# A triangular inversion over 128 tokens, rewritten as two 64x64 inversions on quarters of the array and three small products

## The chip, the cores and the metric

The kernel runs on one core of one Trainium2 chip. The metric is the device time of one execution in microseconds (us), given as the median of several executions. The core has a matrix engine (PE, whose weight loads are shown as PEld), a vector engine (DVE), a scalar engine (ACT), a general engine (POOL) and a queue engine (SP); each works through its own instructions in order and waits for the others at semaphores.

## What is computed

The program is one layer of a decoder: 16 meta tokens and 1024 tokens of width 1024 go through a combined input projection, then through two token mixers (attention in a sliding window, and an RWKV-7 time mix), a merge of both, and a mixture of experts. The change lies in the time mix. Its core, for each of 8 heads with 64 channels, is a scan over the tokens:

```python
def step(S, inp):
    r_t, w_t, k_t, v_t, a_t, b_t = inp
    sa = jnp.einsum('bhij,bhj->bhi', S, a_t)
    S = S * w_t[:, :, None, :] + sa[..., None] * b_t[:, :, None, :] + v_t[..., None] * k_t[:, :, None, :]
    return S, jnp.einsum('bhij,bhj->bhi', S, r_t)
...
_, y = lax.scan(step, S0, (to_t(r), to_t(decay), to_t(k), to_t(v), to_t(-kk), to_t(kk * a)))
```

The kernel does not step token by token. It takes 128 tokens as a block. With A the strictly lower triangular 128x128 matrix of products between the (decayed) a and b vectors of the block's tokens, and W the part of the `sa` rows that comes from the state at the block's start and from the v and k terms, all 128 rows of `sa` are U = T W with T = (I - A)^-1, for each head. U then gives the block's outputs and the next state.

## The kernel before

The whole program is written for the engines by hand: each engine has its own list of instructions, in the order of the code, and `wait_ge` on semaphores ties the lists together. The stages run one after the other: norm and projection (`proj`), the mixing stage (`mix`), the merge (`merge`), routing, the experts, and the combination. Only `mix` and, through shared semaphores, `merge` are touched.

`mix` loops over `NBLK` = 9 blocks of 128 tokens (the first holds padding and the meta tokens). A block's attention and its time mix are interleaved in one `body` per engine, and parts of the next block's preparation (`prep`) are put into this block's gaps. Within `body`, in the order of PE's list:

- PE makes the products of the block's factors (L983, L985) for `mats`, which DVE copies under a mask (L793): `mats[:, h, 0, 0]` holds A transposed for head h. L997 makes A itself for the eight heads, and DVE masks it into the tile `A_m` (L799).
- The inverse is grown by doubling. `Tm` (tile `T_m`) holds T and `TT`, in the same tile, its transpose, both 128x128 for each of 8 heads; POOL's `unit` has filled them with the identity (L895). The masked update at level 1 is taken straight from A (DVE L807 into `Tm`, L810 into `TT`). Then come the passes `l`, six in number (three in block 0). A pass makes X1 = A T for each head (PE L1010, four heads a group, two groups), ACT copies it out of PSUM (L622), PE makes TT X1 = T A T (L1024), and DVE copies from it those entries which the level's mask allows into `Tm` (L824, `copy_predicated`): with the masks of `LEVELS` = 1, 2, 4, 8, 16, triangles of size 2, 4, 8, 16 and 32 are grown. `TT` is kept up by transposing `Tm` on PE (L1014, by a product with the identity) and copying it on ACT (L625).
- Passes 4 and 5 fill plain rectangles of 32 and 64 rows instead: L1027 makes the transposed product too, and ACT copies the rectangles (L654, L655).
- In the gaps of the passes PE is given other work in a fixed place: after pass 0 the low-rank products of the next block (L932), after pass 1 the products for W (L1040, L1042), after pass 2 the transposes of W (L1049), after pass 3 the sums of squares of the next block's keys (`key_sums`, L939), which DVE needs at L750, and after the last pass the transposes of their norms (`key_norms`, L945). DVE has the attention's maximum (reduction L814) between its updates for passes 0 and 1.
- U = T W is one product for each head (L1069), copied by ACT (L665). The state products (L1074 to L1084), the attention's transposes and products, and the output follow, and the last DVE operation of a block is L873.

`T_m` is also used for the transposed attention probabilities (`pT`), so that `unit` can refill it only when those products are done (semaphore `O`).

Each matrix product here is of float32 and shows in the trace as two instructions: eight products are 16 instructions.

## Time and profile before

| what | value |
|---|---|
| median of three executions | 1817.96 us (1815.2 to 1819.05) |
| the profiled execution's own time | 1824.95 us |
| its span, first to last instruction | 1822.1 us |
| mean granted clock of PE | 0.938 |
| PE busy | 1602.7 us (88% of the span) |
| PEld busy | 1252.2 us (69%) |
| DVE busy | 668.3 us (37%) |
| ACT busy | 607.0 us (33%) |
| POOL busy | 79.0 us (4%) |

The span is what the rows cover; the profiled execution's time lies 2.85 us above it. PE's share is a mean over stages that are very unlike: in the projection and with the experts PE is busy nearly all the time, and in the mixing stage the engines take turns. The granted clock is the share of PE's full speed that the chip allowed over a stretch; 1.00 is 2.4 GHz and 0.50 is 1.2 GHz. The columns of each view are named with its rows below.

### The profile page before, as it was taken

How to read it: one execution, taken by the hardware profiler on the slowest of the kernel's cores; microseconds unless marked ns; L12 is line 12 of the kernel's file. 1: busy time of each engine (PE TensorE's matmuls, PEld its weight loads, DVE VectorE, ACT ScalarE, POOL GpSimd, SP SyncE). 2: the span in 40 equal slices, each digit the busy share in tenths (PEclk: the TensorE clock that was granted, in tenths of full speed). 3: DMA queues.
4: the chain of work that ended last, by engine and by line, in shares of the span. 5: the costliest groups of instructions: out<-in, count | busy, mean ns of one | idle time of the engine just before them, and what ended most of it. 6: DMA issues, size and time to landing. Idle time of an engine off the chain costs nothing. (4 is left out here: it accounts for less than half of the span.)

```text
span 1822.1 us, 25656 instructions
## 1 busy us (share of the span) xinstructions
PE 1602.7 (88%) x9366; PEld 1252.2 (69%) x9366; DVE 668.3 (37%) x1388; ACT 607.0 (33%) x1279; POOL 79.0 (4%) x94
## 2 busy tenths in 40 slices
PE   3899999999478898898888887979975999999966
PEld 2899999999478787787787786855542444444432
DVE  3333332111355646546447435423442111111115
ACT  6211112111246475575565644002420111111114
POOL 0000000000000100101101100000010000000012
PEclk9899999999779899999999998989986999999988
DMA  3211112221104314224045303442347999999956
GB/s 118 65 46 46 46 52 69 92 92 69 62 1 118 90 27 117 61 55 117 25 92 121 88 1 110 145 156 101 142 171 299 395 360 366 370 365 369 368 214 248
DMA packets 230744, 266.43 MB, mean 146 GB/s; under 512 B 147360, under 2 KB 193056, under 8 KB 217392
## 3 DMA queue, kind: packets, MB, share of 16 engines
q1 hardware_dynamic: 226096, 249.12, 41.4%
q0 software_dynamic: 4608, 16.78, 2.3%
q8 instruction: 24, 0.39, 0.1%
q14 instruction: 16, 0.13, 0.0%
HBM read 186.19 MB, written 79.69 MB: 146 GB/s over the span
## 5 line engine op out<-in xcount | busy, mean ns | idle before, releaser
L343 PE MATMUL proj_ps<-xh,wh 128*128 128x348 f32 x864 | 279.2, 323 | 8.1 <-DVE wl L392 8.1
L343 PE MATMUL proj_ps<-xh,wl 128*128 128x348 f32 x864 | 278.7, 323 | 0.0
L343 PE MATMUL proj_ps<-xl,wh 128*128 128x348 f32 x864 | 278.2, 322 | 0.0
L1674 PE MATMUL hh_ps<-w_gu,xT 128*128 128x512 f32 x512 | 228.6, 600 | 3.0 <-DMA w_gu<-in_e_up 3.0
L1674 PEld LDWEIGHTS hh_ps<-w_gu,xT 128*128 128x128 f32 x512 | 96.3, 193 | 112.7 <-issue 109.2
L343 PEld LDWEIGHTS proj_ps<-xh,wh 128*128 128x128 f32 x864 | 162.9, 189 | 8.5 <-DVE wl L392 8.5
L343 PEld LDWEIGHTS proj_ps<-xl,wh 128*128 128x128 f32 x864 | 163.3, 189 | 0.0
L343 PEld LDWEIGHTS proj_ps<-xh,wl 128*128 128x128 f32 x864 | 163.0, 189 | 0.0
L1010 PE MATMUL mix_ps<-T_m,mats 128*128 128x128 f32 x816 | 124.5, 304 | 38.3 <-DVE T_m L807 26.4
L392 DVE TENSOR_TENSOR wl<-w_in_sb,wh 128x1024 fp32r<-128x1024 f32 x36 | 44.0, 1226 | 298.0 <-ACT wh L354 298.0
L1010 PEld LDWEIGHTS mix_ps<-T_m,mats 128*128 128x128 f32 x816 | 111.0, 213 | 46.2 <-DVE T_m L807 21.6
L1472 PE MATMUL h_ps<-wout,ms 128*128 128x512 f32 x256 | 115.0, 604 | 9.7 <-DMA aside<-in_c_aside 9.7
L1691 PE MATMUL y_ps<-w_dn,hT 128*128 128x512 f32 x256 | 115.2, 593 | 1.2 <-DVE y L1815 1.2
L622 ACT ACTIVATE X_m<-mix_ps 128x512 f32<-128x512 f32 x102 | 62.3, 611 | 103.8 <-PE mix_ps L1010 103.1
L1024 PE MATMUL mix_ps<-X_m,T_m 128*128 128x128 f32 x688 | 93.6, 289 | 3.0 <-ACT T_m L625 3.0
L1472 PEld LDWEIGHTS h_ps<-wout,ms 128*128 128x128 f32 x256 | 48.4, 194 | 66.0 <-issue 55.9
L1024 PEld LDWEIGHTS mix_ps<-X_m,T_m 128*128 128x128 f32 x688 | 88.3, 202 | 5.8 <-ACT T_m L625 4.9
L360 ACT ACTIVATE raw<-proj_ps 128x1044 f32<-128x1044 f32 x20 | 20.9, 1044 | 194.1 <-PE proj_ps L343 194.1
L1805 DVE SCALAR_TENSOR_TENSOR sg_e<-sg_e,hh_ps 128x256 f32<-128x256 f32 x32 | 13.5, 421 | 195.5 <-ACT sg_e L1736 195.4
L1736 ACT ACTIVATE sg_e<-hh_ps 128x256 f32<-128x256 f32 x32 | 12.3, 384 | 214.2 <-PE hh_ps L1674 214.2
L1691 PEld LDWEIGHTS y_ps<-w_dn,hT 128*128 128x128 f32 x256 | 46.3, 191 | 47.8 <-issue 47.8
L1815 DVE COPY y<-y_ps 128x512 f32<-128x512 f32 x64 | 41.2, 686 | 98.0 <-PE y_ps L1691 98.0
(311 smaller groups left out, 2418.2 us busy)
## 6 DMA issues: line engine op xcount, KB each, us to landing
w_gu<-in_e_gate SPq DMA_DIRECT2D x32, 1024.0 KB, 6.8
w_gu<-in_e_up SPq DMA_DIRECT2D x32, 1024.0 KB, 9.6
w_dn<-in_e_down SPq DMA_DIRECT2D x32, 1024.0 KB, 12.1
x_slots<-cT SPq DMA_DIRECT2D x48, 512.0 KB, 6.6
w_in_sb<-in_w_in SPq DMA_DIRECT2D x36, 512.0 KB, 3.9
xr<-x_slots SPq DMA_DIRECT2D x32, 512.0 KB, 13.2
y_rows<-y SPq DMA_DIRECT2D x32, 512.0 KB, 12.6
bias<-in_c_bias SPq DMA_DIRECT2D x8, 1088.0 KB, 5.9
```

What stands on the lines that cost most here:

```text
L343: last = pe.matmul(ps[:, u, g, 0:GROUP], a[:, u, k], b[:, k, cols], start=(k == 0 and a is wh and b is xh), stop=(k == KD - 1 and b is xl))
L360: act.activation(raw[:, u, 1:1 + TG].rearrange("p (g j) -> p g j", g=NGROUPS), ps[:, u, :, 0:GROUP], ACT.Copy).then_inc(ev, 1)
L392: v.tensor_tensor(wl[:, u], w[:, u], wh[:, u].bitcast(F32), ALU.subtract).then_inc(wl_done, 1)
L622: act.activation(X1[:, hs], wide_ps(3 + g), ACT.Copy).then_inc(s["x1c"], 1)
L1010: last = pe.matmul(wide_ps(3 + g)[:, h % 4], mats[:, h, 0, 0], Tm[:, h], start=True, stop=True)
L1024: last = pe.matmul(wide_ps(5 + g)[:, h % 4], TT[:, h], X1[:, h], start=True, stop=True)
L1472: last = pe.matmul(ps_h[u][:, hf * 512:hf * 512 + 512], ms[:, u, k], wout[:, k, hf * 512:hf * 512 + 512], start=(k == 0), stop=(k == KD - 1))
L1674: last = pe.matmul(ps_h[:, u % 2].rearrange("p a f -> p (a f)"), xT[:, u % 2, k], w[:, u, :, k], start=(k == 0), stop=(k == KD - 1))
L1691: last = pe.matmul(ps_y[:, c], hT[:, u % 2, k], wd[:, u, k, c], start=(k == 0), stop=(k == FK - 1))
L1736: act.activation(sg[:, u % 2], ps_h[:, u % 2, 0], ACT.Tanh, scale=0.5).then_inc(th, 1)
L1805: v.scalar_tensor_tensor(sg[:, u % 2], sg[:, u % 2], 1.0, ps_h[:, u % 2, 0], ALU.add, ALU.mult).then_inc(own, 1)
L1815: v.tensor_copy(y[:, u % 2, c], ps_y[:, c]).then_inc(ye, 1)
```

## The change

In a lower triangular matrix of 128 rows the two 64x64 blocks on the diagonal can be inverted without the block below them. The changed kernel does only this with the doubling: for each head two 64x64 inverses T11 and T22 are kept, in compact tiles. With A21 the lower left block of A, U is then found in three dependent steps: U1 = T11 W1, W2 + A21 U1, and U2 = T22 (W2 + A21 U1).

- `Tm` and `TT` become `[P, PAIRS, 2, HD]`, half as large: token half b lies on partitions 64b to 64b + 63, and each head's block is 64 columns. The attention's `pT` gets a tile of its own. `TF` is a new tile for the finished, transposed inverses. The identity for 64 rows, `id64`, is loaded once at the stage's start; the masks `lev` are 64 columns wide.
- The passes are five (three in block 0, as before). Each product is 64x64x64. It is issued for the two heads of a pair and the two halves in turn, so that successive products lie on different quarters of the array: `quarters` yields the pair, the rows' half b and the columns' half.
- A pass has, for each token half g: eight heads' X1 (PE L1044), the transposes of `Tm` (four, each for a pair of heads, L1048), ACT's copies (L649, L652), eight heads' T A T (L1059), and DVE's masked update from two PSUM banks (L838).
- Pass 0 takes its level-1 update straight from PSUM: A and its transpose are made on PE (new L1021, L1026) as 64x64 blocks; DVE's mask of A (L799) is gone, and the four operations of L807 and L810 become two (L821, L824).
- The last pass (rectangles of 32) makes the transposed product, and DVE's update (L842) goes into `TF`. `final_turns` (PE L1036) has put the transposed inverse that the passes before have reached into PSUM, and ACT copies it to `TF` (L634).
- The last doubling (level 64) is gone. The three steps for U are groups of eight 64x64 products (L1093), each group in two parts of four heads, with ACT's copy of U1, DVE's addition to W2 (L859) and ACT's copy of U2 between them (L684).
- POOL's `unit` waits for U and stands ahead of its bonus terms; before it waited for the output products and stood behind them.
- `merge` reuses the projection's semaphores, with their counts as offsets.

The core of the diff (the remainder are counts of semaphore marks, tile declarations and the merge's offsets; `apart` is one increment of a semaphore that no engine waits for here):

```diff
+        def half(b):
+
+            return slice(HD * b, HD * b + HD)
+
+        def quarters(*halves):
+
+            for pr in range(PAIRS):
+                for e in range(2):
+                    for k, b in enumerate(halves):
+                        f = (e + k) % 2
+                        yield pr, b, f, half(b), half(f)
...
-                for g in range(2):
-                    hs = slice(4 * g, 4 * g + 4)
-                    v.wait_ge(s["mmA"], 2 * i + g + 1)
-                    link.add(v.tensor_tensor(A[:, g:HEADS:2], wide_ps(5 + g), lower[:, :].unsqueeze(1).broadcast_to([P, 4, P]), ALU.mult))
-                v.wait_ge(s["msk"], HEADS * i + HEADS)
+                mask = lambda n, parts: lev[:, n].unsqueeze(1).broadcast_to([P, parts, HD])
+                mask4 = lambda n, rows: lev[rows, n].unsqueeze(1).unsqueeze(1).broadcast_to([rows.stop - rows.start, PAIRS, 2, HD])
                 v.wait_ge(s["unit"], 2 * i + 2)
-                link.join()
-                mask = lambda l, tr: lev[:, l, tr].unsqueeze(1).broadcast_to([P, 4, P])
+                v.wait_ge(s["mmA"], 2 * i + 1)
                 apart(v)
-                for g in range(2):
-                    hs = slice(4 * g, 4 * g + 4)
-                    v.copy_predicated(Tm[:, hs], mask(0, 0), A[:, hs]).then_inc(s["tup"], 1)
-                for g in range(2):
-                    hs = slice(4 * g, 4 * g + 4)
-                    v.copy_predicated(TT[:, hs], mask(0, 1), mats[:, hs, 0, 0]).then_inc(s["tup"], 1)
+                v.copy_predicated(Tm[:, :, :, :], mask4(0, slice(0, P)), split_ps(slice(0, P))).then_inc(s["tup"], 1)
+                v.wait_ge(s["mmA"], 2 * i + 2)
+                apart(v)
+                v.copy_predicated(TT[:, :, :, :].rearrange("p a b c -> p (a b) c"), mask(len(LEVELS), HEADS), bank[1][:, :].rearrange("p (h c) -> p h c", c=HD)).then_inc(s["tup"], 1)
...
+                        if l < PASSES:
+                            apart(v)
+                            v.copy_predicated(Tm[half(g)], mask4(l, half(g)), split_ps(half(g))).then_inc(s["tup"], 1)
+                        else:
+                            v.wait_ge(s["x1c"], marks(m, 0, 0, 2))
+                            apart(v)
+                            v.copy_predicated(TF[half(g)].rearrange("p (a e) c -> p a e c", e=2), mask4(len(LEVELS) + 1, half(g)), split_ps(half(g))).then_inc(s["tinit"], 1)
...
+                v.wait_ge(s["Wc"], 2 * i + 2)
+                for g in range(2):
+                    v.wait_ge(s["U"], 6 * i + 2 + g + 1)
+                    w2 = W[HD:P, 4 * g:4 * g + 4]
+                    v.tensor_tensor(w2, w2, bank[5 + g][HD:P, 0:4 * HD].rearrange("p (h k) -> p h k", k=HD), ALU.add).then_inc(s["Xs"], 1)
...
+                for part, sides in enumerate(((3, 4), (7, 2))):
+                    for g in range(2):
+                        act.wait_ge(s["U"], 6 * i + 4 * part + g + 1)
+                        act.activation(U[HD * part:HD * part + HD, 4 * g:4 * g + 4].rearrange("p h k -> p (h k)"),
+                                       bank[sides[g]][HD * part:HD * part + HD, 0:4 * HD], ACT.Copy).then_inc(s["Uc"], 1)
...
+                apart(pe)
+                for pr, b, e, rb, re in quarters(0, 1):
+                    last = pe.matmul(bank[5 + e][rb, of_pair(pr)], ar[re, pr, 0, rb], bt[re, pr, rb], start=True, stop=True)
+                last.then_inc(s["mmA"], 1)
+                pe.wait_ge(s["tok"], 4 * i + 4)
+                apart(pe)
+                for pr, b, e, rb, re in quarters(0, 1):
+                    last = pe.matmul(bank[1][re, P * pr + HD * b:P * pr + HD * b + HD], bt[re, pr, rb], ar[re, pr, 0, rb], start=True, stop=True)
+                last.then_inc(s["mmA"], 1)
 
                 pe.wait_ge(s["msk"], HEADS * i + HEADS)
+
+                def final_turns():
+                    pe.wait_ge(s["tup"], updates(m) + (2 * PASSES_0 if first else 2 * (PASSES - 1)) + 2)
+                    pe.wait_ge(s["Wc"], 2 * i + 2)
+                    apart(pe)
+                    for pr, b, e, rb, re in quarters(0, 1):
+                        last = pe.matmul(bank[1][rb, P * pr + HD * e:P * pr + HD * e + HD], Tm[rb, pr, e], id64[rb, :], start=True, stop=True)
+                    last.then_inc(s["x1"], 1)
+
                 for l in range(PASSES_0 if first else PASSES):
                     for g in range(2):
-                        hs = range(4 * g, 4 * g + 4)
-                        if l < PASSES - 1:
-                            pe.wait_ge(s["tup"], updates(m) + (g + 1 if l == 0 else 4 + 2 * (l - 1) + g + 1))
-                        else:
-                            pe.wait_ge(s["tinit"], 10 * m + 4 * g + 4)
-                        for h in hs:
-                            last = pe.matmul(wide_ps(3 + g)[:, h % 4], mats[:, h, 0, 0], Tm[:, h], start=True, stop=True)
+                        pe.wait_ge(s["tup"], updates(m) + (1 if l == 0 else 2 + 2 * (l - 1) + g + 1))
+                        apart(pe)
+                        for pr, b, e, rb, re in quarters(g):
+                            last = pe.matmul(bank[3 + b][re, of_pair(pr)], mats[rb, 2 * pr + e, 0, 0, rb], Tm[rb, pr, e], start=True, stop=True)
                         last.then_inc(s["x1"], 1)
-                        if l in TURNED:
-                            for h in hs:
-                                last = pe.transpose(wide_ps(7 if g == 0 else 2)[:, h % 4], Tm[:, h], ident[:, :])
+                        if l > 0:
+                            for pr in range(PAIRS):
+                                last = pe.transpose(bank[7 if g == 0 else 2][:, of_pair(pr)], Tm[half(g), pr].rearrange("p e c -> p (e c)"), id64[half(g), :])
                             last.then_inc(s["x1"], 1)
+                    if l == PASSES - 1:
+                        final_turns()
                     for g in range(2):
-                        hs = range(4 * g, 4 * g + 4)
-                        pe.wait_ge(s["x1c"], firsts(m, l, g, 1))
+                        pe.wait_ge(s["x1c"], marks(m, l, g, 1 if l > 0 else 0))
                         if l == 0:
-                            pe.wait_ge(s["tup"], updates(m) + g + 3)
-
-                        if l < PASSES - 1:
-                            for h in hs:
-                                last = pe.matmul(wide_ps(5 + g)[:, h % 4], TT[:, h], X1[:, h], start=True, stop=True)
-                        if l >= PASSES - 2:
-                            for h in hs:
-                                last = pe.matmul(wide_ps(7 if g == 0 else 2)[:, h % 4], X1[:, h], TT[:, h], start=True, stop=True)
+                            pe.wait_ge(s["tup"], updates(m) + 2)
+                        apart(pe)
+                        for pr, b, e, rb, re in quarters(g):
+                            x, y = (TT, X1) if l < PASSES - 1 else (X1, TT)
+                            last = pe.matmul(bank[5 + e][rb, of_pair(pr)], x[re, pr, b], y[re, pr, b], start=True, stop=True)
                         last.then_inc(s["yy"], 1)
...
+                def small(n, rows_in, rows_out, g, left, right):
+                    for h in range(4 * g, 4 * g + 4):
+                        last = pe.matmul(bank[n][rows_out, HD * (h % 4):HD * (h % 4) + HD], left(h), right(h), start=True, stop=True)
+                    last.then_inc(s["U"], 1)
+
+                upper_rows, lower_rows = slice(0, HD), slice(HD, P)
+                for g in range(2):
+                    pe.wait_ge(*((s["x1c"], marks(-1, 0, 0, 2)) if first else (s["tinit"], 2 * m + 1)))
+                    apart(pe)
+                    small(3 + g, upper_rows, upper_rows, g, lambda h: TF[upper_rows, h], lambda h: W[upper_rows, h])
                 if prep:
                     key_norms(i + 1)
-
-                pe.wait_ge(s["Wc"], 2 * i + 2)
-                if first:
-                    pe.wait_ge(s["x1c"], 4 * PASSES_0)
-                else:
-                    pe.wait_ge(s["tinit"], 10 * m + 10)
-                for h in range(HEADS):
-                    last = pe.matmul(bank[1][:, HD * h:HD * h + HD], TT[:, h], W[:, h], start=True, stop=True)
-                last.then_inc(s["U"], 1)
-                pe.wait_ge(s["Uc"], i + 1)
+                for g in range(2):
+                    pe.wait_ge(s["Uc"], 4 * i + g + 1)
+                    if not first:
+                        pe.wait_ge(s["tinit"], 2 * m + 2)
+                    apart(pe)
+                    small(5 + g, upper_rows, lower_rows, g, lambda h: mats[upper_rows, h, 0, 0, lower_rows], lambda h: U[upper_rows, h])
+                for g in range(2):
+                    pe.wait_ge(s["Xs"], 2 * i + g + 1)
+                    apart(pe)
+                    small(7 if g == 0 else 2, lower_rows, lower_rows, g, lambda h: TF[lower_rows, h], lambda h: W[lower_rows, h])
```

How the rows stand, engine by engine, in the last of the nine blocks (which prepares no further block, so that the key sums and the low-rank products are missing from it; in the other blocks they stand where the list above puts them). A row names the line, the operation, the tile written and the tiles read, and how many such instructions follow each other.

PE from pass 4 to the first state product L1074, before (X1 lies in `X_m`, A transposed in `mats`, W in `A_m`):

```order
L1010 MATMUL mix_ps<-T_m,mats 128x128 x4
L1014 MATMUL mix_ps<-ident,T_m 128x128 x4
L1010 MATMUL mix_ps<-T_m,mats 128x128 x4
L1014 MATMUL mix_ps<-ident,T_m 128x128 x4
L1024 MATMUL mix_ps<-X_m,T_m 128x128 x4
L1027 MATMUL mix_ps<-T_m,X_m 128x128 x4
L1024 MATMUL mix_ps<-X_m,T_m 128x128 x4
L1027 MATMUL mix_ps<-T_m,X_m 128x128 x4
L1010 MATMUL mix_ps<-T_m,mats 128x128 x8
L1027 MATMUL mix_ps<-T_m,X_m 128x128 x8
L1069 MATMUL mix_ps<-A_m,T_m 128x64 x8
L1074 MATMUL mix_ps<-ar,S_m 64x128 x8
```

and with the change, where L1036 is `final_turns`, `X_m` still holds X1, and W and U lie in `A_m`:

```order
L1044 MATMUL mix_ps<-T_m,mats 64x64 x8
L1048 MATMUL mix_ps<-id,T_m 128x64 x4
L1044 MATMUL mix_ps<-T_m,mats 64x64 x8
L1048 MATMUL mix_ps<-id,T_m 128x64 x4
L1036 MATMUL mix_ps<-id,T_m 64x64 x16
L1059 MATMUL mix_ps<-TT_m,X_m 64x64 x16
L1093 MATMUL mix_ps<-A_m,TF_m 64x64 x8
L1093 MATMUL mix_ps<-A_m,mats 64x64 x8
L1093 MATMUL mix_ps<-A_m,TF_m 64x64 x8
L1116 MATMUL mix_ps<-ar,S_m 64x128 x8
```

What moved: pass 5, the last doubling (one row of L1010 and one of L1027), is gone, and the one row of L1069 has become three of L1093, each of which waits for what ACT or DVE made of the one before; pass 4 has one round of products behind its transposes where it had two, and the turning products L1036 in addition.

DVE from the end of the masked copies of `mats` (L793) to the updates, before:

```order
L799 TENSOR_TENSOR A_m<-mix_ps,lower 128x4x128 x2
L807 COPY_PREDICATED T_m<-lev,A_m 128x512 x2
L810 COPY_PREDICATED T_m<-lev,mats 128x512 x2
L814 TENSOR_REDUCE st<-lg 128x8
L815 TENSOR_TENSOR st<-st,sink 128x8
L816 TENSOR_SCALAR st<-st 128x8
L817 TENSOR_TENSOR st<-sink,st 128x8
L824 COPY_PREDICATED T_m<-lev,mix_ps 128x512 x4
```

and with the change, down to the additions for U:

```order
L821 COPY_PREDICATED T_m<-lev,mix_ps 128x512
L824 COPY_PREDICATED TT_m<-lev,mix_ps 128x512
L828 TENSOR_REDUCE st<-lg 128x8
L829 TENSOR_TENSOR st<-st,sink 128x8
L830 TENSOR_SCALAR st<-st 128x8
L831 TENSOR_TENSOR st<-sink,st 128x8
L838 COPY_PREDICATED T_m<-lev,mix_ps 64x512 x4
L851 TENSOR_TENSOR st<-st 128x8
L852 RECIPROCAL st<-st 128x8
L838 COPY_PREDICATED T_m<-lev,mix_ps 64x512 x4
L842 COPY_PREDICATED TF_m<-lev,mix_ps 64x512 x2
L859 TENSOR_TENSOR A_m<-A_m,mix_ps 64x256 x2
```

What moved: the two operations L799 are gone, the four masked copies at level 1 have become two (L821, L824), which read PSUM; the updates L838 write one token half (64 partitions) each, two more go into `TF_m` (L842), and two additions on `A_m` (L859) stand behind them, ahead of everything that DVE does for the block's end.

## Rows read from the trace of the kernel before

**Rows 1.** One line's instructions: durations (ns), first and last start (us), forms.
```profile
L873 DVE TENSOR_TENSOR cT<-X_m,mix_ps x8: 686/688/689, 615.8 to 1109.9; 128x512 f32 x7, 128x512 f32<-128x512 f32 x1
```

**Rows 2.** Timeline of PE: start, us, line, out<-in, weights, moving, count, [idle before].
```profile
771.80 3.42 PE L1010 MATMUL mix_ps<-T_m,mats 128*128 128x128 f32 x16 [2.90 <-DVE T_m L807]
...
778.16 1.16 PE L1010 MATMUL mix_ps<-T_m,mats 128*128 128x128 f32 x8
779.15 0.60 PE L1014 MATMUL mix_ps<-ident,T_m 128*128 128x128 f32 x4
...
783.52 1.09 PE L1040 MATMUL mix_ps<-ar,S_m 64*64 64x128 f32 x16
784.54 1.09 PE L1042 MATMUL mix_ps<-mats,rvtok 128*64 128x128 f32 x16
785.57 1.16 PE L1010 MATMUL mix_ps<-T_m,mats 128*128 128x128 f32 x8
...
795.22 0.95 PE L939 MATMUL mix_ps<-headones,kp 128*128 128x2 f32 x8
797.39 1.16 PE L1010 MATMUL mix_ps<-T_m,mats 128*128 128x128 f32 x8 [1.23 <-DVE T_m L824]
...
799.03 1.91 PE L1010 MATMUL mix_ps<-T_m,mats 128*128 128x128 f32 x8
...
805.60 2.33 PE L1010 MATMUL mix_ps<-T_m,mats 128*128 128x128 f32 x16
...
810.24 2.00 PE L1069 MATMUL mix_ps<-A_m,T_m 128*128 128x64 f32 x16
813.01 1.09 PE L1074 MATMUL mix_ps<-ar,S_m 64*64 64x128 f32 x16 [0.78 <-ACT A_m L665]
```

**Rows 3.** Timeline of DVE in the same block.
```profile
769.58 1.28 DVE L799 TENSOR_TENSOR A_m<-mix_ps,lower 128x512 f32<-128x512 f32 x2
...
773.47 2.40 DVE L814 TENSOR_REDUCE st<-lg 128x8 f32<-128x2176 f32 x1
...
776.69 1.33 DVE L824 COPY_PREDICATED T_m<-lev,mix_ps 128x512 f32<-128x512 uint8 x2 [0.35 <-DVE st L817]
...
796.21 0.17 DVE L750 TENSOR_SCALAR st<-mix_ps 128x8 f32<-128x8 f32 x1 [4.93 <-PE mix_ps L939]
...
796.62 1.33 DVE L824 COPY_PREDICATED T_m<-lev,mix_ps 128x512 f32<-128x512 uint8 x2
```

**Rows 4.** Stretches: length, busy us (count) of each engine, granted clock, DMA, GB/s.
```profile
770.00:772.00 2.00, 0.20 (x1) 0.20 (x2) 1.84 (x4) 0.00 (x0) 0.00 (x0) 0.82 1.00 222
798.00:800.00 2.00, 2.00 (x14) 2.00 (x14) 0.00 (x0) 1.19 (x2) 0.00 (x0) 0.65 0.00 0
812.00:814.00 2.00, 1.22 (x19) 0.97 (x17) 1.83 (x5) 1.73 (x4) 0.00 (x0) 1.00 0.00 0
1106.00:1108.00 2.00, 1.93 (x16) 0.89 (x12) 0.03 (x1) 0.69 (x2) 0.00 (x0) 1.00 0.00 0
1108.00:1110.00 2.00, 0.00 (x0) 0.00 (x0) 1.93 (x6) 0.07 (x1) 0.00 (x0) 0.80 0.00 0
```

**Rows 5.** Timeline of PE in block 0, in this block, in the last block.
```profile
541.78 0.49 PE L1083 MATMUL mix_ps<-A_m,btok 128*64 128x64 f32 x4 [0.78 <-ACT A_m L665]
...
543.30 0.48 PE L1084 MATMUL mix_ps<-rvtok,ktok 128*64 128x64 f32 x4
...
815.83 0.28 PE L1083 MATMUL mix_ps<-A_m,btok 128*64 128x64 f32 x3
...
816.71 0.28 PE L1084 MATMUL mix_ps<-rvtok,ktok 128*64 128x64 f32 x3
...
1091.90 1.78 PE L1074 MATMUL mix_ps<-ar,S_m 64*64 64x128 f32 x16 [0.78 <-ACT A_m L665]
...
1106.27 1.08 PE L1128 MATMUL mix_ps<-pTm,vtok 16*64 16x256 f32 x8
```

**Rows 6.** Timeline of ACT in the same block.
```profile
808.86 0.38 ACT L655 ACTIVATE T_m<-mix_ps 64x256 f32<-64x256 f32 x1 [0.30 <-PE mix_ps L1027]
```

125 lines of the change are left out of this document (58 added, 67 removed).

## The prediction

> **What bounds the kernel now.** I read the span first, then the granted clock by stretches, then one block of the mixing stage engine by engine. Nine blocks run there one after the other. The last DVE operation of a block (L873) starts eight times between 615.8 and 1109.9 us [rows 1], so a block takes (1109.9 - 615.8) / 7 = 70.6 us, and only this stage is touched. Inside a block the engines wait for each other in turn, and the stretch that the change rewrites is the triangular inversion: from the first product of pass 0 at 771.80 to the state products at 813.01 on PE [rows 2], 41.2 us. By passes this is 6.4 (771.80 to 778.16), 7.4, 11.8 for two passes, 8.2, then 4.6 for the last doubling (805.60 to 810.24) and 2.8 for U. Most of it is PE itself: four heads' products, eight instructions, take 1.16 at a time. Three other things set the end at places: DVE's masking ahead of pass 0 (L799, 1.28), its reduction after it (L814, 2.40), and its wait of 4.93 for the key sums ahead of the fourth update (L750) [rows 3]. ACT's copies lie mostly beside PE.
>
> The clock matters as much. The first products of pass 0 take 3.42 us for 16 instructions, and the eight at 799.03 take 1.91 where the eight at 797.39 take 1.16 [rows 2]: at those places the granted clock is 0.50, 1.2 GHz. It fell at 771, with PE idle for 2.90 us ahead of pass 0 [rows 2] and busy 0.20 of the 2 us from 770, and at 798 after the wait for the key sums [rows 4].
>
> **The change part by part.** Prices first, at full and at half clock.
> A product of 64x64 tiles, alternating between two places of the array: 32 such instructions (128x64 weights, 64 columns) start from 815.83 to 816.71 at full clock and from 541.78 to 543.30 at half [rows 5], so 0.030 and 0.054 apart. One half's group of 16 takes 0.49 or 0.87, and the last needs 0.22 or 0.32 to land. Four transposes keep their 128 weight columns: 0.60 for four with 0.27 of landing [rows 2], so 0.44; at half clock I take about twice that, 0.85. A change of tile shape is not free: L1040's sixteen start at 783.52, end 1.09 later, and L1042 starts at 784.54, 0.20 after L1040's last start, where starts lie 0.054 apart [rows 2]: 0.15 more. The old passes have no such change inside, the new ones four. A masked update on DVE still has 512 elements on each partition, so still 0.73 (two take 1.33 [rows 3]; I count 0.13 as what the second overlaps with the first); an ACT copy of 256 elements is 0.38 [rows 6].
>
> A bare pass is then four groups, two times four transposes and four shape changes, and the turn from the last product to the next pass (landing; 0.04 to reach DVE, as the key sums at 795.22 [rows 2] end 0.04 before L750 starts; 0.73 of update; less the second half's group beside it): at full clock 1.96 + 0.88 + 0.60 + 0.50 = 3.9; at half 3.48 + 1.70 + 0.60 + 0.22 = 6.0.
> Pass 0 has no transposes, but 16 low-rank products (about 1.0 as L1040's, 2.0 at half) and at full clock DVE's work between its updates: 0.60 for the second half's mask, 2.40 for the reduction, 0.82 from its end (775.87) to L824 (776.69) [rows 3] and 0.73 make 4.6; at half PE's 3.48 + 2.0 = 5.5.
> Pass 1 carries the 32 products of L1040 and L1042 (783.52 to 785.57, 2.05; 4.1 at half), partly beside the turn: 5.5 and 9.9.
> Pass 2 carries four transposes: 4.4 and 6.9.
> Pass 3 ends with the key sums (0.95 [rows 2]; 1.75 at half), and DVE's 0.41 (796.21 to 796.62 ahead of the update [rows 3]) and 0.73 behind them: 5.5 and 9.1.
> Pass 4 has 16 turning products (32 instructions, 0.95; 1.75): 4.9 and 7.8.
> The old last doubling and U, 7.4, become three dependent products. Their groups of eight sit on one place each, so nothing alternates: 0.48 or 0.87 a group. The chain is two groups, copy 0.38, group, add 0.42, group, copy 0.38, with landings: 4.1, or 4.3 with the key transposes that stand between on PE; at half clock 5.9, or 7.0 with them.
> Sums: 29.2 at full clock, 46.2 at half, against 41.2.
>
> Around this: pass 0 starts 1.4 earlier in both cases, since L799's two operations (1.28) and a wait go and the 64x64 products of A need no mask of their own. The tail after U is unchanged at full clock. At half, L1074 takes 1.78 instead of 1.09 (1091.90 [rows 5] and 813.01 [rows 2]) and the products behind it start slow too: I take 1.7, with 0.7 and 2.4 as ends.
> At nothing I cost: POOL's identity copies, half as long and moved ahead of its bonus terms, because they are needed only by the next block's first update; one more small load at the stage's start, beside a shorter mask load; the semaphores shared with the merging stage. DVE's two adds stand ahead of the next block's factors, which PE's state products cover to within 0.5 us; that goes into the range.
> So a block changes by 29.2 - 41.2 - 1.4 = -13.4 at full clock, and by 46.2 - 41.2 - 1.4 + 1.7 = +5.3 at half.
>
> **Which clock.** In the new passes PE streams some 2.9 of each 4 to 5.5 us even at full clock, two of four array places at a time, and waits several times a pass for ACT or DVE. No stretch of the old block that stayed at full speed was as thin for as long: the thinnest is 812 to 814 with 1.22 of 2 us busy, a single gap between dense stretches. And at the end of the last block PE was busy 1.93 of 2 us from 1106 to 1108, half of it with products on 16 rows and 64 columns, and the clock fell to half already within 1108 to 1110 [rows 4, 5]: products that use a small part of the array seem to hold the clock up less than their busy time says. So I take half clock from pass 0 to U as the likeliest. Eight blocks at +5.3 are +42, and block 0, with three passes, about +1.
>
> The profiled execution took 1824.95 us (span 1822.1), 0.4% above the median 1817.96. The sum is 1824.95 + 43 = 1868; against the median 1861.
>
> The Trainium skill, "TensorEngine Tiling (Array Packing)", Key Properties, states that changing the tiling mode drains TensorE. The row agrees in kind, with 0.20 from start to start; a drain to the end of the landing (0.275) would cost 0.07 more for each of 16 changes in a block, 1.1 us, and the sum would be 1870 instead of 1861.
>
> **Rivals.**
> The clock stays full: the gaps of a pass are about 1 us each, shorter than the 2.9 us ahead of pass 0. Then 8 x -13.4 = -107, 1711. Against it stand the rows at 798 and 1108 [rows 4].
> The clock comes back in part, for instance with the 128x64 products of pass 1 or the whole-array transposes: half the stretch at each level gives (5.3 - 13.4) / 2 = -4.0 a block, -32, 1786. This is the one on the other side that I take most seriously. Break-even lies at 13.4 / 18.7 = 72% of the stretch at half clock; below that share the kernel is faster.
> The 64x64 products do not run beside each other: 64 of them in a pass would cost 0.027 more each at full clock, 8.6 in five passes, leaving -4.8 a block, 1780; at half clock twice that, +17.3 on 5.3 a block, 1999. L1040, on two corners, has its starts 0.054 apart with 128 columns [rows 2], half of what L1010 needs on the whole array (1.16 for eight, the last landing in 0.27: 0.13): they do run in pairs.
>
> **How the numbers follow.** Half clock throughout 0.50, partly 0.35, full 0.13, no overlap 0.02. The likeliest gives 1861; its own range is 1835 to 1890, from +2 a block (the tail at its low end, waits that overlap better) to +9 (shape changes and tail at their high ends). The range for 8 in 10 leaves out the full clock: low 1760, where the partial case has its better end (a third of the stretch at half clock, -13.4 + 6.2 = -7.2 a block), high 1890. About 0.2% is what a measurement of this kernel can tell from no change. Of the first case 0.47 lie slower, 0.02 the same and 0.01 faster; of the second 0.31 faster, 0.02 the same and 0.02 slower; the third is faster, the last split. Together 0.46 faster, 0.05 the same, 0.49 slower.
>
> **What would show it.** The granted clock between pass 0 and U: near 0.50 from end to end in the forecast, near 1.00 in the first rival, both in turn in the second. Small products 0.03 or 0.054 apart; bare passes near 6 us or near 4; the key-sum wait of DVE still there; pass 0 starting about 1.4 us sooner after the masks. I am wrong if the small products keep 0.030 through passes 1 to 4, or if passes stay at 4 to 5.6 us at whatever clock.

## The result, and the profile after

The changed kernel takes 1759.2 us (median of four executions, 1757.85 to 1764.77), the kernel before 1816.9: a ratio of 0.9688, 95% interval 0.9664 to 0.9712. It is 3.1% faster. The forecast was 1861 and slower, and the range's low end was 1760. The profiled execution took 1764.77 us, its span is 1762.8, 59.3 less than before, and the mean granted clock went from 0.938 to 0.920. Ratios in this document leave out single executions that fell in a slower state (one of the four with idle products on a quarter, two of the kernel before); the medians count them.

The last DVE operation of a block is now L896:

```profile
L896 DVE TENSOR_TENSOR cT<-X_m,mix_ps x8: 687/689/689, 605.7 to 1052.0; 128x512 f32 x7, 128x512 f32<-128x512 f32 x1
```

It answers to [rows 1]: (1052.0 - 605.7) / 7 = 63.8 us a block where it was 70.6. Now one block on PE, in the same view as [rows 2], with L1044 as the first products of a pass, L1048 its transposes, L1072 half of the products for W, L962 the key sums, L1093 the products for U and L1116 the first state product:

```profile
736.00 2.19 PE L982 MATMUL mix_ps<-kb,qs 64*128 64x272 f32 x8 [4.54 <-issue]
738.11 1.11 PE L990 MATMUL mix_ps<-ident,rv 128*128 128x128 f32 x4
...
748.99 0.98 PE L1044 MATMUL mix_ps<-T_m,mats 64*64 64x64 f32 x32 [0.88 <-DVE T_m L821]
...
753.42 0.68 PE L1044 MATMUL mix_ps<-T_m,mats 64*64 64x64 f32 x16 [1.03 <-DVE T_m L838]
754.03 0.46 PE L1048 MATMUL mix_ps<-id,T_m 64*128 64x64 f32 x4
...
756.97 1.91 PE L1072 MATMUL mix_ps<-ar,S_m 64*64 64x128 f32 x14
...
759.84 0.68 PE L1044 MATMUL mix_ps<-T_m,mats 64*64 64x64 f32 x16
...
763.67 0.68 PE L1044 MATMUL mix_ps<-T_m,mats 64*64 64x64 f32 x16
...
766.92 1.05 PE L962 MATMUL mix_ps<-headones,kp 128*128 128x2 f32 x8
769.28 1.12 PE L1044 MATMUL mix_ps<-T_m,mats 64*64 64x64 f32 x16 [1.31 <-DVE T_m L838]
...
770.94 1.12 PE L1044 MATMUL mix_ps<-T_m,mats 64*64 64x64 f32 x16
...
776.54 1.11 PE L1093 MATMUL mix_ps<-A_m,TF_m 64*64 64x64 f32 x16 [0.62 <-DVE TF_m L842]
...
781.13 1.09 PE L1116 MATMUL mix_ps<-ar,S_m 64*64 64x128 f32 x16 [0.56 <-ACT A_m L684]
```

The inversion, from pass 0 at 748.99 to L1116 at 781.13, takes 32.1 us where it took 41.2. By the starts of L1044 in the rows the passes take 4.4, 6.4, 3.8, 5.6 and 7.3, and U 4.6. Which of them suffer is told by the clock, in the same view as [rows 4]:

```profile
752.00:754.00 2.00, 0.97 (x24) 0.77 (x20) 1.63 (x4) 1.58 (x7) 0.00 (x0) 1.00 0.99 220
756.00:758.00 2.00, 2.00 (x40) 2.00 (x38) 1.93 (x6) 2.00 (x10) 0.00 (x0) 0.50 0.97 218
764.00:766.00 2.00, 2.00 (x47) 1.73 (x44) 0.17 (x1) 1.76 (x5) 0.00 (x0) 1.00 0.97 221
768.00:770.00 2.00, 0.72 (x14) 0.75 (x16) 1.81 (x4) 0.40 (x2) 0.00 (x0) 0.76 0.00 0
770.00:772.00 2.00, 2.00 (x29) 1.65 (x25) 0.00 (x0) 0.77 (x2) 0.00 (x0) 0.50 0.03 8
776.00:778.00 2.00, 1.46 (x20) 1.42 (x20) 1.13 (x2) 1.84 (x4) 0.00 (x0) 1.00 0.00 0
```

The clock falls after the thin stretch 752 to 754, during pass 1, and again after the wait for the key sums at 768, for most of pass 4, and it is back at 776. In between it is 1.00. Over the whole inversion it is this (the second row; the first is the same stretch in the loop's first round; below it the stretch of before):

```profile
549.59:587.13 37.54, 32.43 (x496) 28.73 (x497) 18.33 (x37) 21.35 (x63) 0.38 (x1) 0.70 0.47 106
748.99:781.13 32.14, 28.12 (x496) 24.90 (x497) 17.88 (x36) 21.65 (x63) 0.39 (x1) 0.84 0.53 119
```

```profile
771.80:813.01 41.21, 38.73 (x320) 36.84 (x321) 18.08 (x38) 27.55 (x71) 0.00 (x0) 0.92 0.33 74
```

A mean of 0.84 means that 2 x 0.16 of 32.14, or 10.3 us, ran at half clock: a third, not all. The wait for the key sums is still there on DVE, in the view of [rows 3]:

```profile
733.50 0.69 DVE L896 TENSOR_TENSOR cT<-X_m,mix_ps 128x512 f32 x1
...
768.01 0.17 DVE L770 TENSOR_SCALAR st<-mix_ps 128x8 f32<-128x8 f32 x1 [3.84 <-PE mix_ps L962]
...
768.42 1.47 DVE L838 COPY_PREDICATED T_m<-lev,mix_ps 64x512 f32<-64x512 uint8 x2
...
778.89 0.89 DVE L859 TENSOR_TENSOR A_m<-A_m,mix_ps 64x256 f32<-64x256 f32 x2 [1.73 <-PE mix_ps L1093]
```

One thing in the PE rows has no counterpart before: 4.54 us of idle time ahead of L982 at 736.00, with "issue" as its reason, which means that PE waited for nothing that the profile shows. L990 is the first product that waits for L896, and it starts 738.11 - 733.50 = 4.6 us after that. Before, L967 (the same product) started 0.84 after L873:

```profile
758.63 0.69 DVE L873 TENSOR_TENSOR cT<-X_m,mix_ps 128x512 f32 x1
```

```profile
759.47 0.63 PE L967 MATMUL mix_ps<-ident,rv 128*128 128x128 f32 x4 [2.02 <-DVE cT L873]
```

PE's loop over seven blocks ends with a branch back to its start. The view of that line gives count and min/median/max of its duration in ns, after and before (PEldq is PE's sequencer):

```profile
L1182 PEldq COMPARE_BRANCH  x7: 83/3552/3644, 601.1 to 988.5; - x7
```

```profile
L1140 PEldq COMPARE_BRANCH  x7: 76/208/220, 611.0 to 1037.7; - x7
```

Six returns take some 3.55 us where they took 0.21 (the seventh leaves the loop). The list of DMA queues has a line for instructions (packets, MB, share); it was 24 packets before, and is now:

```profile
q8 instruction: 83, 1.36, 0.3%
```

These packets of 16 KB now come all through the loop, nine in a round, where before none came between the loop's first round and its end. In the round shown, the branch stands from 728.95 to 732.44 while PE finishes what it had; then PE's list stands still a second time, until 735.89. A packet comes in each of the two waits (from 729.97 and from 733.20).

So a round of the loop, taken between the starts of the last DVE operation in the fourth of these blocks, goes from 71.6 to 64.9 us by these parts: inversion -9.1; from the products of A to pass 0 -1.5; start of the block +3.8; from the first state product to the block's end nothing (17.24 us where it was 17.23). Six such rounds are 39 of the 59.3 us; the last block, with no return ahead of it, gives 8.3, the first block 5.7, the loop's first round 2.7, and some 3 lie ahead of these blocks and behind them.

### The profile page after: what moved, and what is told of

It is laid out like the page before. It is cut to its first block and busy times, and to the rows that moved or that the text cites. A ratio compares the mean times of both kernels' runs of the same rounds, so it can differ in the third digit from the quotient of the medians.

```text
span 1762.8 us, 29839 instructions
## 1 busy us (share of the span) xinstructions
PE 1534.3 (87%) x11358; PEld 1166.5 (66%) x11358; DVE 668.8 (38%) x1386; ACT 560.2 (32%) x1217; POOL 71.6 (4%) x94
## 5 line engine op out<-in xcount | busy, mean ns | idle before, releaser
L1044 PE MATMUL mix_ps<-T_m,mats 64*64 64x64 f32 x1376 | 62.2, 241 | 26.7 <-DVE T_m L838 16.7
L363 ACT ACTIVATE raw<-proj_ps 128x1044 f32<-128x1044 f32 x20 | 20.9, 1044 | 194.8 <-PE proj_ps L346 194.8
L1044 PEld LDWEIGHTS mix_ps<-T_m,mats 64*64 64x64 f32 x1376 | 51.5, 150 | 35.2 <-issue 32.4
L368 ACT ACTIVATE raw<-proj_ps 128x1044 f32<-128x1044 f32 x16 | 16.7, 1044 | 141.9 <-PE proj_ps L346 141.9
L838 DVE COPY_PREDICATED T_m<-lev,mix_ps 64x512 f32<-64x512 uint8 x70 | 50.8, 725 | 28.0 <-PE mix_ps L1059 24.0
L1246 PE MATMUL mrg_ps<-ah,wh_m 128*128 128x512 f32 x128 | 50.6, 395 | 9.6 <-DVE al L1279 9.6
```

The lines of the kernel that those rows point to most:

```text
L363: act.activation(raw[:, u, 1:1 + TG].rearrange("p (g j) -> p g j", g=NGROUPS), ps[:, u, :, 0:GROUP], ACT.Copy).then_inc(ev, 1)
L368: act.activation(raw[:, u, 1:1 + TG].rearrange("p (g j) -> p g j", g=NGROUPS), ps[:, u, :, 0:GROUP], ACT.Tanh, scale=0.5).then_inc(ev, 1)
L838: v.copy_predicated(Tm[half(g)], mask4(l, half(g)), split_ps(half(g))).then_inc(s["tup"], 1)
L1044: last = pe.matmul(bank[3 + b][re, of_pair(pr)], mats[rb, 2 * pr + e, 0, 0, rb], Tm[rb, pr, e], start=True, stop=True)
L1246: last = pe.matmul(ps[:, b], x[:, j % 2, k], y[:, k, rows], start=(k == b * K2 and x is wh and y is ah), stop=(k == (b + 1) * K2 - 1 and y ...
```

## The experiments

Two questions were open: why the block's start became late, and whether the clock fell because PE stood idle or because small products do not hold it up.

**The loop written out**, for the changed kernel and for the one before:

```diff
-            with pe.Fori(1, NBLK - 1) as i:
+            for i in range(1, NBLK - 1):
                 body(i)
```

> The changed kernel with PE's loop over seven blocks written out seven times, nothing else altered. Theory 1 (PE's loop no longer fits what the core keeps of instructions, so that each return to its start waits for instruction packets): in the changed kernel's trace the loop's branch takes 3.55 us where before it took 0.21, and the first products of a block start 4.4 us after the last DVE operation of the block before it, where it was 0.83. Written out there is no branch: that distance goes back to about 0.8 to 1, in six places, and the time falls by 20 to 25 us from 1759, to about 1737 (1733 to 1742). Theory 2 (PE is late at a block's start for another reason, such as ACT's or DVE's work, or instructions come too slowly wherever the boundary is): the distance stays at 4 us or comes back elsewhere, 1759 within 4.

> The kernel before with PE's loop written out in the same way. Theory 1: its loop returns took 0.21 us each, so there is nothing to gain: 1817 within 4, though instruction packets now arrive all through the mixing stage, where there were none inside the loop. Rival (writing a loop out is worth something by itself, since PE's register arithmetic goes): the time falls by about as much as in the changed kernel, 10 to 25 us.

Measured: 1752.3 us, ratio 0.9642 (0.9588 to 0.9696); for the kernel before 1823.0, ratio 1.0008 (0.9988 to 1.0029). In the changed kernel the distance from L896 to the first product that waits for it is 0.83 in all seven places, so the late start did come from the loop. But the time fell less than forecast: its inversions took 31.2 to 37.6 us from round to round, since the clock fell at other places too. The longest is that of the second round. Its clock fell in pass 2, 1.6 us after PE had stood idle for "issue":

```profile
622.08 0.97 PE L1059 MATMUL mix_ps<-X_m,TT_m 64*64 64x64 f32 x30 [0.75 <-issue]
```

```profile
608.77:646.32 37.55, 32.23 (x497) 28.61 (x497) 18.38 (x37) 21.39 (x63) 0.39 (x1) 0.70 0.46 104
```

This idle time ends 2.4 us after an instruction packet begins (619.7). The changed kernel has the same in its loop's first round, which is the one with a mean clock of 0.70: 0.66 us of "issue" in pass 2, 2.3 after a packet, and the clock falls 1.2 us later. In rounds without packets pass 2 has no such wait. So instructions on their way can open gaps of their own; this is read from the times, and no run tested it alone.

**Idle products in PE's gaps**, whole-array ones and ones on a quarter, ahead of passes 0, 1 and 4:

```diff
+            def warm(n):
+                for _ in range(n):
+                    pe.matmul(bank[3][:, 256:384], ident[:, :], ident[:, :], start=True, stop=True)
...
+                warm(3)
...
                             low_rank(i + 1)
+                        warm(4)
...
+                    if l == 3:
+                        warm(5)
```

> The changed kernel with idle products added on PE, whole-array ones of 128x128 by 128 columns whose result nobody reads: three ahead of pass 0, four ahead of pass 1, five ahead of pass 4, each 0.26 us at full clock, at the places where PE stands idle 0.88, 1.03 and 1.31 us. Theory A (the granted clock falls inside the inversion because of PE's idle gaps there): the clock stays at 1.00 from pass 0 to U, pass 1 shrinks from 6.4 to about 5.5 and pass 4 from 7.3 to about 5, so about 3 us a block less, 8 blocks: about 1737 (1732 to 1746). Theory B (the many small products themselves do not hold the clock, gaps or not): the clock still falls in passes 1 to 4, and the time is 1759 to 1767.

> The same places filled for about as long, but with products on one quarter of the array: 64x64 weights by 128 columns, twice as many. Theory A (idle gaps alone decide): as with the whole-array products, 1732 to 1746 and a granted clock of 1.00 through the inversion. Theory C (products on a quarter of the array do less for the clock than their busy time says, which the prediction leaned on): the clock falls in pass 1 and pass 4 as without them, 1757 to 1767.

Measured: 1726.4 us, ratio 0.9485 (0.9436 to 0.9533), and 1736.1, ratio 0.9535 (0.9459 to 0.9611). With the whole-array products the inversion of the loop's later rounds has the clock at 1.00 throughout:

```profile
731.72:760.67 28.95, 26.33 (x515) 23.31 (x515) 17.73 (x36) 20.99 (x63) 0.39 (x1) 1.00 0.54 120
```

```profile
731.72 0.97 PE L1051 MATMUL mix_ps<-T_m,mats 64*64 64x64 f32 x32
...
735.07 1.16 PE L954 MATMUL mix_ps<-ident 128*128 128x128 f32 x8
736.16 0.68 PE L1051 MATMUL mix_ps<-T_m,mats 64*64 64x64 f32 x16
...
741.30 0.68 PE L1051 MATMUL mix_ps<-T_m,mats 64*64 64x64 f32 x16
...
745.67 0.68 PE L1051 MATMUL mix_ps<-T_m,mats 64*64 64x64 f32 x16
...
749.83 1.36 PE L954 MATMUL mix_ps<-ident 128*128 128x128 f32 x10
751.28 0.68 PE L1051 MATMUL mix_ps<-T_m,mats 64*64 64x64 f32 x16
...
756.09 1.11 PE L1103 MATMUL mix_ps<-A_m,TF_m 64*64 64x64 f32 x16 [0.89 <-DVE TF_m L842]
...
760.67 1.09 PE L1126 MATMUL mix_ps<-ar,S_m 64*64 64x128 f32 x16 [0.56 <-ACT A_m L684]
```

L954 are the idle products. Ahead of pass 4 they end where pass 4 begins anyway: from the key sums to pass 4 it is 2.36 us (748.92 to 751.28), as without them (766.92 to 769.28). Pass 1 now takes 5.1 instead of 6.4 and pass 4 4.8 instead of 7.3. The first round is the exception (37.25 us at 0.77): its clock falls after 1.75 us of "issue" in pass 2, 2.3 us after a packet. With the products on a quarter five of the loop's seven inversions are at 1.00 too, and longer by what the fillers themselves delay:

```profile
732.48:763.03 30.55, 28.02 (x536) 25.26 (x535) 17.50 (x35) 21.20 (x63) 0.39 (x1) 1.00 0.50 112
```

In the other two, the second and third rounds, the mean is 0.90. In the second the clock fell at pass 4, although PE had been busy for 2.00 of each 2 us from 622 on:

```profile
628.00:630.00 2.00, 2.00 (x22) 2.00 (x22) 1.75 (x4) 0.32 (x2) 0.00 (x0) 0.99 0.00 0
630.00:632.00 2.00, 2.00 (x27) 1.76 (x25) 0.00 (x0) 0.53 (x2) 0.00 (x0) 0.50 0.00 0
```

Theory A, the idle gaps, holds for most rounds. In this kernel, the one with whole-array products and the one with products at every gap (below), the clock stays at 1.00 in 17 of the 20 loop inversions that have the gaps filled and no such wait for "issue"; without idle products it fell in every one. Theory C falls as the rule, but the three others (two here, one with whole-array products at every gap) have no idle time above 0.6 us in the inversion ahead of the fall, and what pulled the clock down in them stays open.

A by-product contradicted the obvious reading of the first experiment. The loop of the kernel with whole-array products is longer than the changed kernel's by twelve products and an increment, and still its returns are short and the instruction packets are gone:

```profile
L1192 PEldq COMPARE_BRANCH  x7: 76/208/220, 600.4 to 947.5; - x7
```

```profile
q8 instruction: 30, 0.49, 0.1%
```

**The loop moved, or made longer.** 29 increments of the semaphore that no engine waits for, ahead of the loop; or 49 of them in it:

```diff
+            for _ in range(29):
+                apart(pe)
             with pe.Fori(1, NBLK - 1) as i:
```

> The changed kernel with 29 semaphore increments (of the counter that nobody waits for) on PE between the first block and its loop; the loop itself is untouched. The kernel with whole-array idle products has a longer loop than the changed kernel, and yet its loop returns took 0.21 us and no instruction packets came inside the loop. Theory P (where the loop lies among PE's instructions decides whether its start is still there at the return; that kernel moved it by about this much): the seven returns take 0.2 us, no instruction packets between the loop's second round and its end, and the distance from the last DVE operation to the next block's first products is 0.83; about 20 us less than 1759, 1739 (1733 to 1752, since the granted clock may fall at other places). Theory S (what is inside the loop decides): returns of 3.5 us as in the changed kernel, 1759 within 5.

> The changed kernel with 49 semaphore increments on PE inside the loop, at the three places where the idle products stood (16, 16 and 17 of them, ahead of passes 0, 1 and 4), and none ahead of the loop: about the length that the whole-array idle products gave the loop. Theory P: the loop's start is where it was, so the returns still take 3.5 us, and the time is 1759 to 1766. Theory S: the returns take 0.2 us and the time falls to about 1739. The increments occupy PE's list for about 0.8 us at each place, where PE stands idle anyway, and are no products: by the theory that idle gaps pull the clock down the granted clock falls in passes 1 and 4 as in the changed kernel.

Measured: 1732.3 us, ratio 0.9503 (0.9442 to 0.9564), against 1791.2, ratio 0.9840 (0.9810 to 0.9869). The branch in the two:

```profile
L1184 PEldq COMPARE_BRANCH  x7: 83/215/220, 598.9 to 956.0; - x7
```

```profile
L1188 PEldq COMPARE_BRANCH  x7: 83/3577/3688, 598.3 to 1015.0; - x7
```

Moving the loop by 29 instructions takes the late start away; making it longer by about as much as the idle products did takes nothing away. So what is inside the loop does not decide, and its place in PE's list does: theory P. It is not the whole rule, as one kernel below has short returns and a long one at one and the same place. Of the 29.8 us between the spans of the two profiled executions (1762.8 and 1733.0), 22 are the six late starts, and 6 are the loop's inversions, which spent less time at half clock. The time of the longer loop was misjudged: the increments come 0.15 us apart, not 0.05, and delay PE by up to 2 us at a place (from the products of A to pass 0 it is 4.5 us instead of 2.5), and the loop's inversions are longer, 33.7 to 37.7 us.

**The order of the small products**, with the four pairs of heads one after the other on the same quarter:

```diff
-            for pr in range(PAIRS):
-                for e in range(2):
-                    for k, b in enumerate(halves):
-                        f = (e + k) % 2
+            for e in range(2):
+                for k, b in enumerate(halves):
+                    f = (e + k) % 2
+                    for pr in range(PAIRS):
                         yield pr, b, f, half(b), half(f)
```

> The changed kernel with the small products in another order: the four pairs of heads follow each other on the same quarter of the array, and only then comes the next quarter; the same products, none left out. If products overlap only with those on another quarter (the prediction's small-product price of 0.030 us rests on that, against 0.054 one behind the other), each of the 416 product instructions of a block's inversion (64 for A twice, 64 in each of five passes less the last one's turns, 32 turning ones) costs up to 0.024 more; about two thirds of that is on the path: 6 us a block, about 1759 + 50 = 1809 (1785 to 1830). If the order does not matter, 1759 within 5.

Measured: 1816.6 us, ratio 0.9976 (0.9961 to 0.9991). Without idle products nearly the whole gain hangs on this order. In pass 0 the 32 instructions take 1.5 us where they took 0.98, both at full clock:

```profile
766.25 1.49 PE L1044 MATMUL mix_ps<-T_m,mats 64*64 64x64 f32 x32
767.83 1.51 PE L1059 MATMUL mix_ps<-X_m,TT_m 64*64 64x64 f32 x32
```

The stretches of this kernel (the inversion, then two of 2 us in the middle of U):

```profile
766.25:804.69 38.44, 35.51 (x499) 32.36 (x498) 18.60 (x37) 22.04 (x63) 0.39 (x1) 0.78 0.43 97
798.00:800.00 2.00, 2.00 (x18) 1.88 (x17) 0.34 (x1) 0.81 (x3) 0.00 (x0) 0.50 0.00 0
800.00:802.00 2.00, 2.00 (x17) 1.67 (x16) 0.38 (x1) 0.00 (x0) 0.00 (x0) 0.50 0.00 0
```

PE is busy for all of 798 to 802, with products for U on a single quarter and four whole-array transposes, and the clock stays at 0.50, so idle gaps alone do not explain why it stays down here. That called for the same order with the idle products.

> The small products in the order that keeps to one quarter for four pairs, with the whole-array idle products ahead of passes 0, 1 and 4 in addition. Without them that order left PE busy 1.87 to 2.00 of each 2 us from 796 to 804 in the trace and the granted clock at 0.50 all that while, where idle gaps cannot be the reason. Theory A (gaps alone decide): with the gaps filled the clock is at 1.00 through the inversion as in the paired kernel with idle products, and the stretch from pass 0 to the state products, 38.4 us with 16.7 at half clock, falls to about 33; the time from 1817 to about 1760, or 1740 if the loop's returns are short as well (they were in the paired kernel with the same additions). Theory D (how little of the array is at work counts beside the gaps): the clock still falls to half in part of each inversion, 5 us or more of it, and the stretch stays above 34.5.

Measured: 1759.0 us, ratio 0.9663 (0.9628 to 0.9697).

```profile
742.37:774.98 32.61, 31.20 (x515) 28.34 (x515) 17.64 (x36) 21.59 (x63) 0.39 (x1) 1.00 0.43 96
```

With the gaps filled the clock does not fall, and the inversion takes 32.6 as theory A said. So the gaps make it fall; that in the unfilled kernel it stays down through busy products on single quarters is a second thing, and what brings it back was not settled. At full clock on both sides the order is worth 32.6 - 28.95 = 3.7 us in the inversion. Of the 57 us that the other order cost without idle products (1816.6 against 1759.2) 33 are left with them (1759.0 against 1726.4); the others went with the clock.

**What the change is worth at equal clock.** The kernel before and the changed one, both with idle products at every gap, those at a block's end among them:

> The kernel with whole-array idle products in the inversion, with nine more behind each block's last transposes (where PE waits some 2.6 us for the next block) and thirteen in the first block ahead of the key transposes (an idle 3.4 us). Theory A (idle gaps decide the clock): the stretch of 3.4 us at half clock at each block's first products goes, 8.3 to 7.1 us there, and so does the half clock of the first loop round (its inversion took 37.3 us instead of 29.0): 6 times 1.2 and 8, so 15 us less than the 1726 of that kernel, 1711 (1706 to 1720); the returns of the loop may become slow again (20 us more) if its new place in the list is a bad one. Rival (the clock at a block's first products falls for another reason): 1726 within 4.

> The kernel before with whole-array idle products where PE stands idle: seven ahead of pass 0 (its gap is 2.9 us), five ahead of pass 4 (behind the key sums), nine at each block's end, thirteen in the first block ahead of the key transposes. It says what the change is worth when the clock is at 1.00 on both sides: the changed kernel with such products took 1716. Theory (a half-clock stretch costs about 0.4 us for each of its microseconds, and the rest is the work itself): the old inversion, 6.3 of 41.2 us at half clock, falls to about 38.5, and the first products of a block from 8.3 to 7.1; 8 times 3.9, so 1817 - 31 = 1786 (1778 to 1795), and the change is worth 70 us at equal clock. Rival (most of the changed kernel's gain with idle products is the idle products', not the change's): below 1760.

Measured: 1716.1 us, ratio 0.9430 (0.9393 to 0.9468), the fastest version of all; and 1796.6, ratio 0.9902 (0.9875 to 0.9930). In the first of the two kernels the first round's inversion is at 1.00 and takes 29.16, and the wait for "issue" in it is gone as well. One of its six returns still took 3.48 us, and nine packets came around it; the other five took 0.22, at the same place in the list. The old inversion at full clock takes what was forecast, 38.5:

```profile
758.66:797.18 38.52, 36.78 (x331) 34.93 (x331) 18.13 (x38) 27.44 (x71) 0.00 (x0) 1.00 0.39 87
```

Its rounds are 4 us shorter; that the median gained less than forecast is in part because the forecast's clock was that of one profiled execution, which took 1824.95 us where the median of before is 1817. The two kernels with idle products at every gap stand at 0.9430 / 0.9902 = 0.952. The change is worth more than the first comparison shows; part of it was lost to the clock and to the loop's returns.

| kernel | us | ratio to before, 95% |
|---|---|---|
| changed | 1759.2 | 0.9688 (0.9664 to 0.9712) |
| changed, loop moved by 29 instructions | 1732.3 | 0.9503 (0.9442 to 0.9564) |
| changed, idle products at three places | 1726.4 | 0.9485 (0.9436 to 0.9533) |
| changed, idle products at every gap | 1716.1 | 0.9430 (0.9393 to 0.9468) |
| before, idle products at every gap | 1796.6 | 0.9902 (0.9875 to 0.9930) |

## Why the prediction was wrong

**Which clock: the step that failed.** The prediction took half clock from pass 0 to U as the likeliest. It was at half for 10.3 of 32.1 us in most rounds. The argument was that the new passes are thin, and that small products hold the clock up less than their busy time says; filling the gaps, with small products too, kept the clock up in 17 of 20 inversions, so it was mostly gaps that pulled it down, and in most rounds it fell at two places only: after the thin stretch beside the reduction, and after the wait for the key sums. Both stood in [rows 3]. The row from 1108 to 1110 [rows 4], taken as a sign that products on a small part of the array hold the clock less, has PE busy 0.00: PE stood idle there after four whole-array transposes (to 1107.93 in the trace), so that row shows a gap and not thin work. The argument was not all wrong: three inversions lost the clock with PE busy, and what those have in common is not known.

**The two sums held, the one at half clock by an estimate only.** At full clock the prediction had 29.2 for the inversion; the kernel with idle products takes 28.95, with 4.4, 5.1, 4.4, 5.6, 4.8 and 4.6 for the five passes and U where the working had 4.6, 5.5, 4.4, 5.5, 4.9 and 4.3. At half clock it had 46.2. No round was at half throughout, but the first loop round had a mean of 0.70, so 22.5 of 37.54 us at half: (37.54 - 28.95) / 22.5 is 0.38 us for each at half clock, and 28.95 / (1 - 0.38) gives 46.7, an estimate from these two rows. By the same price 10.3 us at half clock cost 3.9; it was 32.1 - 28.95 = 3.2.

**The second rival was the right one**, with its better end: a third at half, -7.2 a block, 1760. That the time came out so near to it is in part luck. The inversion and what lies ahead of it gained 9.07 + 1.46 = 10.5 a block, more than its 7.2, and the late start took 3.8 back. The 7.2 had been read off a straight line between the two sums, 29.2 + 17.0 / 3 = 34.9 for the inversion, as if a third of the time were a third of the work: at half clock less is done in that time, and 28.95 + 10.3 x 0.38 = 32.9 is the better line.

**The loop's returns are missing from the prediction.** No term, rival or bound speaks of instructions, although the change adds product instructions to each round on PE (in the inversion 496 where there were 320, by the counts of the stretches above). The six late starts cost 3.5 to 3.9 us each (4.33 to 4.77 from L896 to L990, where it was 0.83), 22 in all. The kernel with the loop moved shows about the time without them, 1732, below the range. The Trainium skill, "Runtime: NRT & Kernel Launch", section "Instruction fetch mechanics", states that instructions are fetched in blocks of 16 KiB (256 of them), and that a taken branch to a target outside the window of two blocks that is then at hand has to wait for a fetch. The trace agrees on the blocks and the wait: packets of 16 KB, 3.55 us a return, and none of either in the later rounds of the moved loop. It differs on the window: the moved loop has some 1,630 recorded instructions on PE a round, more than two such blocks, and its returns took 0.21 us. The section also gives this wait as a reason to unroll; here the written-out loop had no late start either, but it was not the faster cure (1752 against 1732), since its clock fell elsewhere.

**The smaller steps.** Pass 0 starts 1.5 us sooner after the products of A (1.4 forecast). The tail's +1.7 belonged to half clock and did not come: 17.24 us where it was 17.23. The first block was forecast at +1 and gave -5.7, since its passes ran at full clock. The price of a shape change held: L1044's sixteen at 753.42 give way to L1048 at 754.03, 0.61 later, against 16 x 0.030 + 0.15 = 0.63. So did the prices of small products at full clock: on two quarters in turn L1044's sixteen start (0.68 - 0.22) / 15 = 0.031 apart, and L1093's, all on one quarter, (1.11 - 0.22) / 15 = 0.059, where the working had 0.030 and 0.057.

**The drain.** That row also speaks on the rule cited in the prediction (the Trainium skill, "TensorEngine Tiling (Array Packing)", Key Properties: a change of tiling mode drains the engine). L1048 starts at 754.03, before L1044's last has landed (753.42 + 0.68 = 754.10), so the wait looks shorter than a drain to the end of the landing, and the 1.1 us a block that such a drain would have added did not show. The profile models the ends of products, so 0.07 us is not proof.

**No overlap**, the third rival, was rightly set aside: products on different quarters do run beside each other. Its price, 8.6 us for five passes at full clock, was not tested: in the order without pairs neighbours on different quarters still overlap where the quarter changes, and it cost 3.7 in the inversion and 1.0 ahead of it (from the products of A to pass 0 3.66 against 2.70, both with idle products).

## What to carry to other kernels

Cost a stretch at both clock levels, but then look for the single idle gaps that bring the lower one, and bound its share of the stretch by them instead of taking all or nothing. Filling such gaps with work that nobody reads gave 1.0% on the kernel before, and 0.8% between two changed versions without the late starts but for one (0.9503 to 0.9430, with intervals that overlap a little). When a change adds instructions to a loop, look at the loop's branch and the instruction packets; whether its return is cheap can hang on where the loop lies, and a few instructions ahead of it are a cheap test.

## What was not expected of the hardware

- 29 instructions ahead of a loop went with 1.9% of the whole kernel, most of it by the late starts (22 of the 29.8 us between the profiled executions): the branch takes 0.21 us or 3.55 us for the same loop, and a longer loop (by 49 instructions) can have the short one.
- At half clock PE can be busy for 2.00 of 2 us with products on a single quarter and a few whole-array transposes, and the clock stays at 0.50; with the gaps ahead of them filled the same products ran at 1.00. What decides the return was not tried further.
- The clock can fall without an idle gap: with idle products on a quarter PE was busy for 2.00 of each 2 us from 622 to 632, and it fell at 630.
- Small products that keep to one quarter start 0.059 us apart at full clock, on two quarters in turn 0.031, and in pass 0, with all four quarters in its list, 0.025 on the mean ((0.98 - 0.22 for the landing) / 31). With four pairs on each quarter before the next it is 0.041 ((1.49 - 0.22) / 31), a mean of products on one quarter and of the overlap where the quarter changes.
